# The last tile's router logits from its unscaled row, and a new order of the opening's modulation and roots, in a one-core transformer layer

### What does this kernel compute?

```python
mod = silu(c) @ w_ada + b_ada                  # 6 parts of 1024 columns: sh1, sc1, g1, sh2, sc2, g2
h = rms_norm(x, norm1) * (1 + sc1) + sh1       # opening
proj = h @ w_in + b_in
...                                            # attention, mLSTM and pooling, joined as "mixed"
x = x + g1 * (mixed @ w_out)
h2 = rms_norm(x, norm2) * (1 + sc2) + sh2
scores = sigmoid(h2 @ w_router)                # 16 experts, one group of 4 chosen, top 2 in it
...                                            # expert MLPs on h2, summed by gate
x = x + g2 * moe(h2)
```

### What was edited?

In the opening PE multiplies the third and fourth parts of `w_ada` back to back, and only then makes the columns of both; DVE copies both parts before it adds the biases of both. The columns of the fourth part go to another bank. ACT squares tiles 4 and 5 ahead of the second modulation, and then does all squares and roots of the later tiles ahead of all its copies of transposed tiles; DVE normalises all later tiles ahead of its copies. In the output projection the router weights of the last tile are scaled by its column of scales while tile 3 is worked on, and the sum of shift times router weights is made by one small matmul in the turn of tile 5. PE transposes the last tile's x itself, without waiting for `h2`, and multiplies it by the scaled weights; DVE then scales the 16 logits by the token's s and adds the shift sum. The dummy exponential ahead of the last copies is gone, and the exponential is now two instructions. Two transfers of single columns of `mod_rows` are added.

```diff
@@ -271,6 +271,10 @@
         def side(t):
             return 1 if t == CTX_TILE else 0
 
+        def column_bank(n):
+
+            return bank(3 if n == EARLY - 1 else 6)
+
         def part_bank(n):
 
             return 4 + n if n < 2 else n - 2
@@ -341,16 +345,13 @@
                     act.wait_ge(x_turned1, t + 1)
                     nc.scalar.activation(hT[:, 0:4, t * P:(t + 1) * P], bank(2 * (t % 2)).rearrange("p (k t) -> p k t", k=4), ACT.Copy).then_inc(ht_act, 1)
                 modulate(0)
+                squares_of(1)
                 modulate(1)
-                squares_of(1)
                 root_of(1)
-                squares_of(2)
-                evacuate(FIRST_TILES)
-                root_of(2)
-                evacuate(FIRST_TILES + 1)
-                squares_of(3)
-                root_of(3)
-                for t in range(FIRST_TILES + 2, NT):
+                for n in range(2, len(BATCHES)):
+                    squares_of(n)
+                    root_of(n)
+                for t in range(FIRST_TILES, NT):
                     evacuate(t)
 
             @block.vector
@@ -371,7 +372,7 @@
                     dve.wait_ge(mod_mm, n + 1)
                     part, k0 = 1 - n % 2, 4 * (n // 2)
                     out = modc[:, part, k0:k0 + 4, :]
-                    src = bank(6)[:, 8 * n:8 * n + 8].rearrange("p (k v) -> p k v", v=2)
+                    src = column_bank(n)[:, 8 * n:8 * n + 8].rearrange("p (k v) -> p k v", v=2)
                     add = nc.vector.tensor_tensor(out, src, bc(bcol[:, part, k0:k0 + 4][:, :, None], (P, 4, 2)), ALU.add)
                     if part:
                         st.link(add)
@@ -407,17 +408,19 @@
                     nc.vector.tensor_copy(hT[:, 4:KD, t * P:(t + 1) * P], bank(2 * (t % 2) + 1).rearrange("p (k t) -> p k t", k=4)).then_inc(ht_dve, 1)
                 dve.wait_ge(const_ready, 32)
                 st.link(nc.vector.tensor_scalar(bcol[:, 1, :], bcol[:, 1, :], 1.0, None, ALU.add))
-                for half in range(2):
-                    for n in (2 * half, 2 * half + 1):
-                        parts(n)
-                        columns(n)
-                    modulate(half)
-                batch(1)
-                batch(2)
-                evacuate(FIRST_TILES)
-                evacuate(FIRST_TILES + 1)
-                batch(3)
-                for t in range(FIRST_TILES + 2, NT):
+                parts(0)
+                columns(0)
+                parts(1)
+                columns(1)
+                modulate(0)
+                parts(2)
+                parts(3)
+                columns(2)
+                columns(3)
+                modulate(1)
+                for n in range(1, len(BATCHES)):
+                    batch(n)
+                for t in range(FIRST_TILES, NT):
                     evacuate(t)
 
             @block.tensor
@@ -433,7 +436,7 @@
                 def columns(n):
                     pe.wait_ge(part_cp, n + 1)
                     for k in range(4):
-                        last = nc.tensor.matmul(bank(6)[:, 8 * n + 2 * k:8 * n + 2 * k + 2], pm[n % 2][:, k * P:(k + 1) * P], sel2, start=True, stop=True)
+                        last = nc.tensor.matmul(column_bank(n)[:, 8 * n + 2 * k:8 * n + 2 * k + 2], pm[n % 2][:, k * P:(k + 1) * P], sel2, start=True, stop=True)
                     last.then_inc(mod_mm, 1)
 
                 def turn(t):
@@ -463,9 +466,10 @@
                 pe.wait_ge(w_first_in, 16)
                 half_unit(0, 0)
                 half_unit(1, 0)
-                for n in range(2, EARLY):
-                    parts(n)
-                    columns(n)
+                parts(2)
+                parts(3)
+                columns(2)
+                columns(3)
                 half_unit(2, 0)
                 for b in range(FIRST_UNITS):
                     half_unit(b, 1)
@@ -1402,6 +1406,8 @@
         sq_junk = ar.take([D])
         after_tiles = ar.at
         wr = ar.take([KD, NE])
+        col_last, wr_last, wr_shift, shift_w, lg_shift, lg_last = ar.take([2, KD]), ar.take([KD, NE]), ar.take([KD, NE]), ar.take([NE]), ar.take([NE]), ar.take([NE])
+        ones_in = ar.take([P])
         before, iota, pad_id = ar.take([P]), ar.take([P]), ar.take([2])
         brr, oids, tok_f = ar.take([NE]), ar.take([OVERS]), ar.take([NT])
         expert_rows = ar.take([3, NE])
@@ -1471,6 +1477,8 @@
         o_turned, o_cp, o_mm, o_add, mix_rdy = (sem(n) for n in ("mix_turned", "mix_copied", "out_mm", "out_add", "mix_ready"))
         x1_stored, h2_stored = sem("x1_stored"), [sem(f"h2_stored{n}") for n in range(RING)]
         sq2, mean2, guess2 = sem("n2_squares"), sem("n2_mean"), sem("n2_guess")
+        SHIFT_AT = 5
+        shift_cp, cols_in, wr_rdy, shift_mm, last_lg = sem("shift_logits_copied"), sem("last_columns_in"), sem("last_router_ready"), sem("shift_logits_mm"), sem("last_logits")
         h2_rdy, h_turned, h_cp, lg_mm = sem("h2_ready"), sem("h2_turned"), sem("h2_copied"), sem("logits_mm")
         r_exp, both_rdy, pos_mm = sem("router_exp"), sem("picked"), sem("position_mm")
         cnt_mm, order_rdy = sem("count_mm"), sem("order_ready")
@@ -1575,6 +1583,8 @@
                     sp.dma_start(row, mod_row(part)).then_inc(rows_in, 16)
                 sp.dma_start(wr, w_router.rearrange("(k p) n -> p k n", p=P)).then_inc(wr_in, 16)
                 load_x(2)
+                for n, part in enumerate((4, 3)):
+                    sp.dma_start(col_last[:, n, :], bass.AP(mod_rows.tensor, (6 * side(NT - 1) + part) * D, [[1, P], [P, KD]])).then_inc(cols_in, 16)
                 sp.dma_start(before, k_before).then_inc(r_in, 16)
                 sp.dma_start(iota, bass.AP(k_iota.tensor, 0, [[0, P], [1, P]])).then_inc(r_in, 16)
                 sp.dma_start(pad_id, k_pad).then_inc(r_in, 16)
@@ -1761,12 +1771,20 @@
                         last = nc.tensor.transpose(ps[:, 2 * BANK + k * P:2 * BANK + (k + 1) * P], h2[t % RING][:, k * P:(k + 1) * P], ident)
                     last.then_inc(h_turned, 1)
 
+                def turn_last():
+                    pe.wait_ge(o_add, 2 * NT)
+                    pe.wait_ge(h_cp, NT - 1)
+                    for k in range(KD):
+                        last = nc.tensor.transpose(ps[:, 2 * BANK + k * P:2 * BANK + (k + 1) * P], xt[(NT - 1) % RING][:, k * P:(k + 1) * P], ident)
+                    last.then_inc(h_turned, 1)
+
                 def logits(t):
                     if t == 0:
                         pe.wait_ge(wr_in, 16)
                     pe.wait_ge(h_cp, t + 1)
+                    w = wr_last if t == NT - 1 else wr
                     for k in range(KD):
-                        last = nc.tensor.matmul(bank(7)[:, t * NE:(t + 1) * NE], h2T[t % 2][:, k, :], wr[:, k, :], start=(k == 0), stop=(k == KD - 1))
+                        last = nc.tensor.matmul(bank(7)[:, t * NE:(t + 1) * NE], h2T[t % 2][:, k, :], w[:, k, :], start=(k == 0), stop=(k == KD - 1))
                     last.then_inc(lg_mm, 1)
 
                 turn_mix(0)
@@ -1780,8 +1798,13 @@
                         turn_h2(t - 1)
                     project(t, 1, range(4, KD))
                     if t:
+                        if t == SHIFT_AT + 1:
+                            pe.wait_ge(shift_cp, 1)
                         logits(t - 1)
-                turn_h2(NT - 1)
+                    if t == SHIFT_AT:
+                        pe.wait_ge(wr_rdy, 1)
+                        nc.tensor.matmul(bank(7)[:, NEt:NEt + NE], ones_in, shift_w, start=True, stop=True).then_inc(shift_mm, 1)
+                turn_last()
                 logits(NT - 1)
 
                 pe.wait_ge(r_in, 112)
@@ -1939,10 +1963,10 @@
                     if t:
                         h2_cols(t - 1)
                 root(NT - 1)
-                nc.scalar.activation(sq_junk[:, 0:1], ident[:, 0:1], ACT.Exp)
                 h2_cols(NT - 1)
-                act.wait_ge(lg_mm, NT)
-                nc.scalar.activation(lg, bank(7)[:, 0:NEt], ACT.Exp, scale=-1.0).then_inc(r_exp, 1)
+                act.wait_ge(last_lg, 1)
+                nc.scalar.activation(lg[:, 0:NEt - NE], bank(7)[:, 0:NEt - NE], ACT.Exp, scale=-1.0).then_inc(r_exp, 1)
+                nc.scalar.activation(lg[:, NEt - NE:NEt], lg_last, ACT.Exp, scale=-1.0).then_inc(r_exp, 1)
 
                 def square(t, turn):
                     act.wait_ge(sums_in[t // 3], 48 * (turn + 1))
@@ -2054,7 +2078,20 @@
                     dve.wait_ge(o_add, 2 * (t + 1))
                     st.link(v.scalar_tensor_tensor(out=h, in0=x, scalar=y2[:, t:t + 1], in1=scale_row[:, side(t), :], op0=ALU.mult, op1=ALU.mult))
                     v.tensor_tensor(h, h, shift_row[:, side(t), :], ALU.add).then_inc(h2_rdy, 1)
-
+                    if t == SHIFT_AT - 2:
+                        dve.wait_ge(wr_in, 16)
+                        dve.wait_ge(cols_in, 32)
+                        st.add(v.memset(ones_in, 1.0))
```

(12 more changed lines are left out.)

### What does the profiler show before the change?

The page is one execution under the profiler, slowest core; times in us unless marked ns, Lnnn a source line. Parts: engine busy times, 40 slices in busy tenths (PEclk is TensorE's granted clock), DMA queues, the critical chain, the costliest instruction groups (busy, mean ns, idle before and its releaser), DMA issues. The chain is left out here.

```text
span 1407.4 us, 16559 instructions
## 1 busy us (share of the span) xinstructions
PE 1276.2 (91%) x6482; PEld 886.7 (63%) x6482; DVE 511.8 (36%) x1410; ACT 301.6 (21%) x712; POOL 124.2 (9%) x104
## 2 busy tenths in 40 slices
PE   4899999999998999987689997399999999999992
PEld 2454444544676777887445544387878787787781
DVE  2411462111113666689534334712121212222235
ACT  3400000032101555569312111011000001100031
POOL 0010000000002010000000000151201112111101
PEclk9999999999999899979799998589999999999996
DMA  9299440110315030042441212756869679796795
GB/s 327 96 341 187 168 138 27 46 45 0 82 45 75 6 46 2 9 134 77 162 129 61 87 62 89 291 204 221 295 176 309 199 250 309 239 310 230 269 344 192
DMA packets 130827, 220.92 MB, mean 157 GB/s; under 512 B 41189, under 2 KB 60517, under 8 KB 130599
## 3 DMA queue, kind: packets, MB, share of 16 engines
q1 hardware_dynamic: 118059, 187.84, 40.7%
q0 software_dynamic: 9440, 31.92, 8.1%
q10 hardware_dynamic: 3248, 0.08, 0.1%
HBM read 190.43 MB, written 32.48 MB: 158 GB/s over the span
## 5 line engine op out<-in xcount | busy, mean ns | idle before, releaser
L1825 PEld LDWEIGHTS ps<-sb 128*128 128x128 f32 x2048 | 288.9, 191 | 6.0 <-issue 5.4
L1825 PE MATMUL ps<-sb 128*128 128x192 f32 (+2 forms) x2048 | 291.8, 304 | 0.4 <-DVE sb L2222 0.4
L657 PE MATMUL ps<-sb 128*128 128x384 f32 (+1 forms) x576 | 175.8, 463 | 1.2 <-DMA sb<-in_w_in 1.2
L654 PE MATMUL ps<-sb 128*128 128x512 f32 (+1 forms) x528 | 167.6, 478 | 1.9 <-PEq L278 1.9
L657 PEld LDWEIGHTS ps<-sb 128*128 128x128 f32 x576 | 107.8, 189 | 70.8 <-issue 4.2
L654 PEld LDWEIGHTS ps<-sb 128*128 128x128 f32 x528 | 85.0, 190 | 86.8 <-issue 86.5
L1752 PE MATMUL ps<-sb 128*128 128x512 f32 x288 | 134.3, 622 | 0.0
L1843 PE MATMUL ps<-sb 128*128 128x512 f32 x256 | 114.2, 600 | 2.6 <-DVE sb L2222 2.5
L2219 DVE TENSOR_TENSOR sb<-ps,sb 128x192 f32<-128x192 f32 (+2 forms) x64 | 21.0, 329 | 244.3 <-ACT sb L1962 244.3
L1752 PEld LDWEIGHTS ps<-sb 128*128 128x128 f32 x288 | 56.7, 202 | 65.8 <-issue 65.8
L1843 PEld LDWEIGHTS ps<-sb 128*128 128x128 f32 x256 | 48.3, 193 | 57.5 <-issue 57.2
(11 more groups left out here) (331 smaller groups left out, 1339.7 us busy)
## 6 DMA issues: line engine op xcount, KB each, us to landing
sb<-in_w_gate SPq DMA_DIRECT2D x16, 2048.0 KB, 8.6
sb<-in_w_up SPq DMA_DIRECT2D x16, 2048.0 KB, 14.5
sb<-in_w_down SPq DMA_DIRECT2D x32, 1024.0 KB, 11.0
sb<-in_w_ada SPq DMA_DIRECT2D x12, 2048.0 KB, 15.0
sb<-in_w_in SPq DMA_DIRECT2D x7, 1536.0 KB, 6.7
sb<-in_x_all SPq DMA_DIRECT2D x18, 512.0 KB, 7.3
h_rows<-sb POOLq DMA_DIRECT2D x12, 512.0 KB, 5.3
sb<-r_rows SPq DMA_DIRECT2D x18, 256.0 KB, 3.4
```

What stands on the lines that cost most here:

```text
L654: last = nc.tensor.matmul(bank(unit_bank(i))[0:m, 0:tn], w[:, k, b * m:(b + 1) * m], hT[:, k, t0:t0 + tn], start=(k == 0), stop=(k == KD - 1))
L657: last = nc.tensor.matmul(bank(unit_bank(i))[:, 0:m], hT[:, k, t0:t0 + P], w[:, k, 0:m], start=(k == 0), stop=(k == KD - 1))
L1825: last = nc.tensor.matmul(bank(f % 2)[:, n * CAP:n * CAP + cap], gate_w(w_of[odd], n, k, f), xT[:, k, odd * CAP:odd * CAP + cap], start=(k ...
```

### What were the times without the change?

| | before |
|---|---|
| median of three runs, us | 1407.52 (1406.17 to 1409.34) |
| profiled execution, us | 1409.02 |
| span of its profile, us | 1407.4 |
| mean granted clock of TensorE | 0.944 of full |
| PE busy | 1276.2 us (91%) |
| DVE busy | 511.8 us (36%) |
| ACT busy | 301.6 us (21%) |
| opening block, from the timeline | 0 to 68.9 us |
| last output projection tile to first expert matmul | 863 to 921 us |

### What did the forecast say?

The prediction took both edits to act where PE waits on a serial chain that nothing overlaps. Savings of 5.5 us at the last tile and 3.2 us in the opening, 8.7 us off 1407.5, gave 1399.0 us, range 1395.5 to 1402.5.

### Did it help?

The kernel now needs 0.54% less time.

| | before | after |
|---|---|---|
| median, us (7 runs each) | 1406.25 (1406.01 to 1411.38) | 1400.72 (1395.77 to 1403.38) |
| ratio to before | | 0.9946, 95% interval 0.9924 to 0.9968 |
| profiled execution, us | 1409.02 | 1401.92 |
| span of its profile, us | 1407.4 | 1400.3 |
| mean granted clock of TensorE | 0.944 | 0.943 |

The kernel became 0.54% faster, which is 7.6 us of 1406.25 (the interval is 4.5 to 10.7 us). That is the difference of the means of the seven runs; the two medians lie 5.5 us apart. 1399.0 had been forecast, 8.5 us less than the median known then.

What follows compares the result with a forecast made beforehand.

Steps and rivals of the forecast that it cites:

- The ranking of the experts would start about 5.5 us earlier: At the last tile's router: ranking starts near 870.4 instead of 875.87, saving 5.5 us, or 4.5 us at the lower clock.
- The logits would end about when DVE finishes `h2`: At the last tile: with x transposed directly, logits end near 868.5 us, about when DVE finishes h2 at 868.7.
- The opening would gain 2.2 us by the parts back to back and 1.0 us by the earlier normalisation: In the opening: a hidden copy with two handovers, and a removed 0.99 us wait for DVE, together save 3.2 us.
- the first term: In the opening: third and fourth parts of w_ada back to back hide one copy and two handovers, about 2.2 us.
- What the opening gains would reach the end: Opening to kernel end: nothing overlaps PE's serial chain there, so the 3.2 us cut should reach the end.
- The strongest way to end slower: Later matmuls: 20 us at the slow logits' rate cost about 10 us, giving 1409 us; chance of slower 0.03.

### Why was the prediction right, and which of its steps were off?

The changed kernel took 0.9946 of the time before (0.9924 to 0.9968), 7.6 us less, where 8.5 us less had been forecast. The main cause is the last tile: with only its logits changed, and the old opening, the kernel took 0.9965 of before (0.9945 to 0.9984), 4.9 us less, and when PE's transposes were made to wait for the scaled rows again, the rest of the change being left in, only 0.9983 (0.9964 to 1.0003) remained, which can't be told from no change.

1. *The ranking of the experts would start about 5.5 us earlier, since PE no longer waits for `h2`, DVE's scaled rows, or 4.5 us earlier if the logits run at the lower clock.* Right, and the size lies between the two. From the last addition to x to the ranking it was 12.8 us before and 8.0 us after, a gain of 4.85 us. PE's transposes moved from behind `h2` to right behind the addition, and ACT's copies, the logits and the table load now run beside DVE's work on `h2`. With the wait put back the distance was 14.0 us, so the early start is the cause. (It is 1.2 us over the distance before, mostly since DVE now clears its tables behind the logits and not while it waits for them.)

2. *The logits would end about when DVE finishes `h2`.* This was the mis-sized term of the last tile. They took 3.12 us, not the 1.85 us of the tile before, because PE paused 1.48 us for ACT's copies and the granted clock fell to the lower of its two levels, 1.2 GHz, while they ran; DVE waited 0.82 us. With three unread matmuls in that pause, in one execution, the logits took 1.96 us at the full clock, DVE did not wait, and the distance shrank from 8.0 to 7.1 us. DVE then cleared its tables for 1.28 us, as forecast, and the ranking followed that, since the exponentials were done 0.8 us earlier; clearing part of them in the wait of 0.82 us was not tried.

3. *The opening would gain 2.2 us by the parts back to back and 1.0 us by the earlier normalisation, 3.2 us in all.* The sizes were near within the opening: from the third part to the next block of projections 7.38 us became 5.38, and from there to the end of the block 1.6 us more were saved, of which 1.2 us are PE's wait of 0.99 us for DVE's normalised rows and a shorter one of 0.20 behind it. The working of the first term was off: it put a group of the small column matmuls at 0.55 us, and a group took 1.05 us, so PE needed about 1 us more than reckoned; 1.6 of the 2.0 us saved are two waits of 0.81 us for DVE's copies. A low clock ahead of these parts took some back: the same sixteen matmuls took 8.50 us before and 9.71 us after. That differs from one execution to the next and not with the change: it was 9.96 and 10.01 us in two runs with the old opening, and 8.59 to 8.80 us in three with the new one. The block ended 3.0 us earlier.

4. *What the opening gains would reach the end.* This is the step that is least borne out; its reason, that nothing overlaps the chain in the opening, says nothing of the blocks behind it. With the opening alone changed the kernel took 0.9984 of before (0.9966 to 1.0002), 2.3 us less, and the interval holds 0. In its profile PE reached a part of the modulation weights before its transfer had landed: a wait of 2.42 us, and then a part at half the clock that took 3.62 us instead of 1.92; both together, 4.1 us, used up the gain. The blocks behind the opening did not absorb a longer one: with 10.3 us of unread matmuls added to it the kernel became 13.8 us slower (ratio 1.0072 to 1.0123), and the same kind of wait stood there too, 2.94 us. Nor did the wait grow with an early start: with the whole change it was 0.36 us, with the old opening and the new last tile 1.2 us. So it is likely that the gain is passed on, but that was not shown: it is of the size of what one execution's transfers and clock add or take. How much of the 3 us arrives on average is open: the runs of the opening alone say between -0.3 and 4.8 us, and the whole change saved 2.7 us more than the last tile alone, which lies in the noise of both.

5. *The strongest way to end slower: the clock lowered for 20 us more of the later matmuls.* This didn't happen at the router. PE was at the lower clock from about 865 us to 917 us after, and from 867 to 925 before; the first sixty-four expert matmuls (128 rows) took 21.96 us instead of 22.96. The profiled run did lose to the clock elsewhere, in a stretch that the change doesn't touch: the attention took 145 us at a mean clock of 0.92, against 143 us at 0.94. It took 144.7 us in the run with the longer opening too, which has nothing of the change.

The sum came out because its largest term, at the last tile, was read from a wait that had nothing else to hide behind. That the total came within a microsecond or two is in part luck: the last tile was worth 4.9 us where 5.5 had been put, and the opening's 3.2 us can't be told from nothing by themselves. The changed kernel's runs lie between 1395.8 and 1403.4 us, from a granted clock of 0.950 with a span of 1394.0 us to one of 0.944 with 1401.7 us; a forecast for this kernel can't be much narrower than that.

### What carries over to other kernels?

At the end of a pipelined loop nothing overlaps the last tile, so look there for a factor that can be pulled out of a product: the columns' scale can go into the weights ahead of time and the rows' scale into the small result, and the wide elementwise pass leaves the path. When such a chain is shortened, read the clock as well as the waits, since an engine that pauses between two short bursts may do the second one at half rate. A gain of 0.2% early in a long program shows in the rows but hardly in the total; a known length added at the same place, large enough to be measured, shows whether the blocks behind take up a longer one, though not yet that they pass on a gain.

### What did the runs show of the hardware?

A pause of PE cost twice. In the run with only the opening changed and in that with the opening made longer PE waited 2.42 and 2.94 us for a transfer after a long stretch of matmuls at the full clock, and the part behind ran at a granted clock of 0.51 and 0.63 and took 3.62 and 2.95 us. Behind waits of 0.36, 0.87 and 1.24 us at the same place, in the changed kernel, in the run with the wait for `h2` put back and in that with only the last tile changed, the same part took 1.92 or 1.93 us. At the router a pause of 1.48 us was followed by the lower clock.

ACT's table load did not wait for what the exponential behind it waits for. It ran at 864.73 for 1.28 us, right behind the copies, and the exponential waited 2.17 us more for DVE, so no dummy exponential was needed in front of it. The Trainium skill, "ScalarE: Activation LUTs", section "What ACT_TABLE_LOAD costs", gives 1283 ns for the load and about 1380 ns more for a drain. The trace agrees on the first; of the second it shows nothing, neither ahead of the load (the copies end at 863.65 + 1.06 = 864.71) nor behind it, as these rows of the kernel before show, where the dummy exponential starts 0.02 us after its load.

```profile
865.37 1.28 ACT L1942 ACT_TABLE_LOAD   x1
...
866.67 0.20 ACT L1942 ACTIVATE sb<-sb 128x1 f32<-128x1 f32 x1
```
